# Ten 128x130 projection tiles in three split products instead of one full f32 product

**Profiler page.** How to read it: one execution, slowest core, us unless ns; L and a number is a source line. 1 busy time by engine, 2 the same in 40 slices (tenths; PEclk the granted TensorE clock), 3 DMA queues, 4 the chain that set the end, 5 groups by cost and what they waited for, 6 DMA issues and landing times.

```text
span 658.0 us, 9267 instructions; the slowest of 8 cores (644.0 to 658.0 us)
## 1 busy us (share of the span) xinstructions
PE 577.2 (88%) x3582; PEld 485.8 (74%) x3582; DVE 414.1 (63%) x924; ACT 201.3 (31%) x330; POOL 97.0 (15%) x96
## 2 busy tenths in 40 slices
PE   2769999499997979998998998889889798988996
PEld 1347888388885868776677676879889798888885
DVE  6779667888674739797895687432223244444585
ACT  4354533212310222324322334230111333332473
POOL 1532021400341012220330000000000012122300
PEclk9779999799996989898996999996989989999999
DMA  8991265301455361341421354576978758888992
GB/s 241 320 328 66 64 191 129 97 33 48 108 153 132 114 171 41 101 107 62 110 97 35 98 132 152 140 251 186 314 243 279 255 180 268 282 271 271 285 359 99
DMA packets 45164, 112.11 MB, mean 170 GB/s; under 512 B 12225, under 2 KB 19521, under 8 KB 44738
## 3 DMA queue, kind: packets, MB, share of 16 engines
q1 hardware_dynamic: 39074, 93.21, 46.6%
q10 hardware_dynamic: 6048, 18.33, 9.5%
HBM read 107.44 MB, written 2.90 MB: 168 GB/s over the span
## 4 chain that ended last, share of the span: by engine, by line
PE 50%; DVE 25%; DMA 17%; issue 3%; ACT 3%; SPq 2%; DVEq 0%; ACTq 0%
PE pA L610 9%; PE pA L656 7%; DMA w_raw<-in_w_up 7%; PE pB L656 6%; PE pX L1001 5%; DMA w_raw<-in_w_in 4%; PE pB L610 4%; DMA ada_ring<-in_ada 3%; PE pB L670 2%; PE pA L670 2%; PE pY L689 2%; DVE ada_ring L1436 2%; DVE d_s L1789 1%; PE pB L753 1%; PE pY L610 1%
## 5 line engine op out<-in xcount | busy, mean ns | idle before, releaser
L1436 DVE CUSTOM_DVE_ANT_0 ada_ring<-ada_ring,c_bc 128x1024 f32<-128x1024 f32 x34 | 40.2, 1219 | 43.9 <-DMA ada_ring<-in_ada 43.4
L610 PE MATMUL pA<-h_hi,w_hi 128*128 128x512 f32 x176 | 60.0, 422 | 4.1 <-DVE u_tile L1530 4.1
L583 POOL CAST w_hi<-w_raw 128x1024 fp32r<-128x1024 f32 x18 | 24.2, 1343 | 242.8 <-DMA w_raw<-in_w_in 242.7
L610 PE MATMUL pA<-h_hi,w_lo 128*128 128x512 f32 x176 | 55.9, 400 | 0.0
L610 PE MATMUL pA<-h_lo,w_hi 128*128 128x512 f32 x176 | 55.9, 400 | 0.0
L656 PE MATMUL pA<-h,w_raw 128*128 128x130 f32 x352 | 43.7, 277 | 8.5 <-DMA w_raw<-in_w_up 8.4
L590 POOL CAST act_hi<-f_act 128x128 fp32r<-128x128 f32 x22 | 11.5, 521 | 264.3 <-DVE f_act L1861 264.3
L656 PE MATMUL pB<-h,w_raw 128*128 128x130 f32 x352 | 45.2, 283 | 4.6 <-DVE h L1845 2.9
L656 PEld LDWEIGHTS pA<-h,w_raw 128*128 128x128 f32 x352 | 41.2, 191 | 9.9 <-issue 9.9
L585 POOL TENSOR_TENSOR w_lo<-w_raw,w_hi 128x1024 fp32r<-128x1024 f32 x18 | 47.0, 2609 | 1.4
L656 PEld LDWEIGHTS pB<-h,w_raw 128*128 128x128 f32 x352 | 42.6, 196 | 5.8 <-issue 5.8
(11 more groups left out here) (413 smaller groups left out, 1132.6 us busy)
## 6 DMA issues: line engine op xcount, KB each, us to landing
w_raw<-in_w_in SPq DMA_DIRECT2D x52, 512.0 KB, 6.2
w_raw<-in_w_up SPq DMA_DIRECT2D x44, 512.0 KB, 5.7
ada_ring<-in_ada ACTq DMA_DIRECT2D x16, 1024.0 KB, 8.3
down_raw<-in_w_down SPq DMA_DIRECT2D x22, 512.0 KB, 9.6
ada_place<-in_ada SPq DMA_DIRECT2D x7, 1024.0 KB, 24.3
w_raw<-in_w_branch SPq DMA_DIRECT2D x12, 512.0 KB, 6.1
w_raw<-in_w_out SPq DMA_DIRECT2D x8, 512.0 KB, 5.0
xT<-in_x SPq DMA_DIRECT2D x3, 1024.0 KB, 12.4
```

Of the source, the lines that this page charges most:

```text
L583: g.tensor_copy(hi_place(i), w_raw[:, u % RAW]).then_inc(s("w_hi_done"), 1)
L610: ins = mm(dst[:, hf * HALF:(hf + 1) * HALF], w[:, k, :], h[:, k, hf * HALF:(hf + 1) * HALF], start=start, stop=stop)
L1436: return v.tensor_tensor_reduce(out=tile, in0=tile, in1=c_bc[:], scale=1.0, scalar=0.0, op0=MUL, op1=ADD, accum_out=mod_raw[:, n:n + 1])
```

**Starting point.**

| | before |
|---|---|
| time, median of 3 runs | 662.28 us (662.08 to 662.43) |
| span of the profiled execution, slowest core | 658.0 us (cores 644.0 to 658.0) |
| TensorE busy | 577.2 us (88%) |
| VectorE busy | 414.1 us (63%) |
| ScalarE busy | 201.3 us (31%) |
| GpSimd busy | 97.0 us (15%), 18 weight splits among it |
| DMA | 112.11 MB, mean 170 GB/s |
| chain that ended last | TensorE 50%, VectorE 25%, DMA 17% |

**Task.**

```python
h = rms_norm(x, norm1_g[l]) * (1.0 + sc1) + sh1
proj = h @ w_in[l]
gq, gk, gv, gr, glr, su, dq, dk, dv, gates = jnp.split(proj, split_pts, axis=-1)
o_a = gla_mixer(gq, gk, gv, gr, glr, ...)       # gated linear attention, 4 heads
o_b = s5_mixer(su, ...)                          # state space
o_c = diff_attention(dq, dk, dv, ...)            # 4 heads
g_a, g_b, g_c = jnp.split(jax.nn.sigmoid(gates), 3, axis=-1)
```

**Change tried.** The ten own tiles of queries and output gates get a new kind, "N". GpSimd splits their weights as it does for the wide tiles, and TensorE computes each slice from the halves in three products over the last 130 columns of `h_hi` and `h_lo`. The 24 merge gate tiles stay as they were.

```diff
+    def own(name, col):
+        tiles.append((name, "N", [("w_in", in_tile(col), 0, KD)]))
...
     def gq(i):
-        win(("gq", i), C_GQ + i * P)
+        own(("gq", i), C_GQ + i * P)
     def gr(hd):
-        win(("gr", hd), C_GR + hd * P)
+        own(("gr", hd), C_GR + hd * P)
...
-    prefix_tiles = [n for n, t in enumerate(tiles) if t[1] == "P"]
+    split_tiles = [n for n, t in enumerate(tiles) if t[1] in ("P", "N")]
...
-        for i, n in enumerate(prefix_tiles):
+        for i, n in enumerate(split_tiles):
             u = first_unit[n]
             pool.wait_ge(w_loaded[u % RAW], 16 * (u // RAW + 1))
             if i >= HI:
-                full(pool, tiles[prefix_tiles[i - HI]][0])
+                full(pool, tiles[split_tiles[i - HI]][0])
             g.tensor_copy(hi_place(i), w_raw[:, u % RAW]).then_inc(s("w_hi_done"), 1)
             pool.wait_ge(s("w_hi_done"), i + 1)
             g.tensor_tensor(w_lo[:, u % RAW], w_raw[:, u % RAW], hi_place(i).bitcast(F32), SUB).then_inc(s("w_split"), 1)
...
+        def own_columns(name):
+
+            n, dst = number[name], start_tile(name)
+            i = split_tiles.index(n)
+            pe.wait_ge(s("w_split"), i + 1)
+            hi, lo = hi_place(i), w_lo[:, first_unit[n] % RAW]
+            for k in range(KD):
+                mm(dst[:, 0:NQ], hi[:, k, :], h_hi[:, k, Q0:T], start=(k == 0), stop=False)
+                mm(dst[:, 0:NQ], hi[:, k, :], h_lo[:, k, Q0:T], start=False, stop=False)
+                ins = mm(dst[:, 0:NQ], lo[:, k, :], h_hi[:, k, Q0:T], start=False, stop=(k == KD - 1))
+            ends(name, ins)
...
-        rows(("gq", 0), h_q)
-        rows(("gr", 0), h_q)
+        own_columns(("gq", 0))
+        own_columns(("gr", 0))
         values_T(1)
-        rows(("gr", 1), h_q)
+        own_columns(("gr", 1))
...
-        rows(("gq", 1), h_q)
+        own_columns(("gq", 1))
...
-        rows(("gr", 2), h_q)
+        own_columns(("gr", 2))
         values_T(3)
-        rows(("gr", 3), h_q)
+        own_columns(("gr", 3))
...
-        rows(("dq", 0), h_q)
+        own_columns(("dq", 0))
...
-                rows(("dq", h + 1), h_q)
+                own_columns(("dq", h + 1))
```

More of the change, by code:

```diff
@@ L167, in schedule @@
     u(3)
-    win(("dq", 0), C_DQ)
+    own(("dq", 0), C_DQ)
     aux(("PT", 1), ("K", 1))
@@ L176, in schedule @@
         if h < DH - 1:
-            win(("dq", h + 1), C_DQ + (h + 1) * P)
+            own(("dq", h + 1), C_DQ + (h + 1) * P)
     for n in range(3 * KD):
@@ L619, in with_hi @@
                 return
-            product(slots[n][0], hi_place(prefix_tiles.index(n)), h_hi, k, start=(k == 0))
+            product(slots[n][0], hi_place(split_tiles.index(n)), h_hi, k, start=(k == 0))
             product(slots[n][0], w_lo[:, first_unit[n] % RAW], h_hi, k)
@@ L625, in with_lo @@
             n = number[name]
-            w = lr_w if name == "lr" else hi_place(prefix_tiles.index(n))
+            w = lr_w if name == "lr" else hi_place(split_tiles.index(n))
             ins = product(slots[n][0], w, h_lo, k, stop=(k == KD - 1))
@@ L638, in window @@
             start_tile(name)
-            pe.wait_ge(s("w_split"), prefix_tiles.index(number[name]) + 1)
+            pe.wait_ge(s("w_split"), split_tiles.index(number[name]) + 1)
             for k in range(KD):
```

**Effect.** Run time went up by 2.6%.

The kernel became slower: the ratio of its time to that of the kernel before is 1.0261, 95% interval 1.0195 to 1.0328, which is 17 us on 662.3. (Three of its five executions had one die at a lower clock and are left out; the other two took 679.0 and 681.5 us.) The profiled execution took 679.01 us, and its slowest core, core 6, spans 676.8 us. Rows of the kernel after are from that core.

What follows compares the result with a forecast made beforehand. The prediction took a chain passing between TensorE and VectorE to set the end. It added about +1 us for TensorE's own tiles and +4 for VectorE under splits to 662.3, about 667 us, range 660.5 to 680 us.

Steps and rivals of the forecast that it cites:

- +1 us of TensorE: Own tiles on the chain, about 108 to 400 us: 24 split products replacing 16 instructions, -0.6 to +2.4 us, about +1.
- +4 us of VectorE standing still under GpSimd's splits: Ten more splits of 3.5 us on GpSimd: each can cost VectorE 1.8 us and more; about +4 us.
- worse case: Split products of only 130 columns run much slower than 512, at twice a tile's cost or more: 680 us and above, one in eight.
- A split product: In an own tile on TensorE: held at its weights, 70 to 92 ns each, 1.7 to 2.2 us a tile.
- Six tiles on the chain: About six of the ten own tiles lie on the TensorE-VectorE chain: -0.6 to +2.4 us, about +1.
- four of ten: Splits for the second GLA queries near 123 us and about three others hit chain work, about 1 to 2 us each.
- the tiny copies near 123 us: VectorE work cited as slowed: sixteen tiny copies beside two splits took 7.55 us; second GLA query splits fall near 123 us.
- The splits in the attention stage: No separate size for this stage; splits other than the about four on chain work were said to fall into waits.

**Why the prediction was right in direction and too small.**

The prediction was +5 us (667 us, with a range to 680), from +1 us of TensorE and +4 us of VectorE standing still under GpSimd's splits. Measured were +17 us. Both mechanisms were right, but both terms were far too small, and the low clock of TensorE in the attention stage was no term at all. That the time still fell into the range rests on a worse case drawn for another reason.

**Main cause.** Two costs in two stages. First, the new weight splits on GpSimd hold up VectorE in the GLA stage: with the splits alone, and the float32 products as before, the kernel took 2.0% longer, and the first state-space states began at 188.4 us instead of 173.7. Second, the three products of 130 columns a slice lengthen the attention stage, mostly because TensorE spends more of it at the low clock: with these products alone and no new split it took 199.1 us instead of 189.6 (and 187.9 in a second profile of the kernel before), the whole kernel 1.7% longer. In the changed kernel the first states came 12.6 us later and the attention stage took 9.4 us more.

**A split product was put at 70 to 92 ns, a tile at -0.1 to +0.4 us.** It takes 111 ns at full clock, a tile 2.67 us for 1.79, +0.9 us. The bound was drawn from products of 17 columns and transposes of 64. Its 92 ns is a mean: by the starts of its own rows the four instructions with 128-row weights took 0.55 us, 137 ns each, and the eight with 64-row weights 69 ns each, so the ones with full weights lay above 111 ns and not below it. That the columns don't set the pace was right: 256 columns take 120 ns, 130 columns 111. That the weights do is likely: with 64 weight columns and 128 moving ones an instruction took 59 ns. The Trainium skill, "TensorE: Matmul & The Clock Gate", section "LDWEIGHTS (loading the stationary operand)", gives the columns of the weights over 1.2 as nanoseconds, by which 128 columns are an estimated 107 ns; this trace agrees at full clock, at 111 ns; at the low clock a product started every 213 ns. So three split products of 128-column weights were not cheaper than the two instructions of a float32 product, which also take 111 to 112 ns each.

**Six tiles on the chain were put at +1 us in all.** At the measured length six would be 6 x 0.9 = 5 us. With the products alone the first states came only 0.7 us later, though four GLA tiles lie before them: they went into a wait of TensorE for VectorE there, 8.5 us before and 6.7 us then (core 6). The four attention queries are an estimated 3.5 us of the 9.4 that their stage gained.

**The clock had no term.** The rest of the attention stage's gain goes with the low clock, not with waiting: TensorE was idle for 12.9 us of the stage before and 11.1 us after, while its mean clock fell from 0.95 to 0.91. Three kernels with 130-column split products for the attention queries had 199.0, 199.1 and 199.8 us there, at a granted clock of 0.90 to 0.91; two with the same number of products over 256 columns had 194.1 and 192.9 us at 0.94; three with float32 products 187.9 to 189.6 us at 0.95. A product that is 8 ns longer at full clock made the stage about 6 us shorter. With 256 columns and no new splits the whole kernel took 1.004 times the kernel before, with 130 columns 1.017 times, each beside the kernel before in its own sitting. Why the clock stays low for longer with 130 columns is open.

**The splits were put at 1 to 2 us for four of ten, +4 us in all.** This is the larger miss: with the splits alone the first states came 14.7 us later. The mechanism was as described: four rows of VectorE work that took 5.96 us took 12.93 us beside three splits. Wrong was where it bites. The forecast looked at the tiny copies near 123 us; over the eight cores these took 1.4 to 7.6 us before the change and 4.3 to 4.5 us after, so its 7.55 us was the row of one core. What hurt were the splits of the first query and gate tiles, which start as soon as their weights land, near 90 us, long before TensorE wants them, while VectorE is on the way to the first GLA keys. TensorE then waits 4.9 us where it had not waited, and again 4.3 us at 177 us. Between the two its clock stands at 0.50 for some 20 us, but beyond what the splits alone cost that shows in no time: the product before which TensorE stood idle for 8.5 us in the kernel before started at 135.7 us, and at 136.2 us with the splits alone, where the clock was back by 120 us (medians of the cores; 128.5 us before).

**The splits in the attention stage fell into waits,** as the forecast assumed for most of them: with the splits alone this stage took 188.4 us.

**The chance that 130 columns run at a much lower rate** (one in eight, 680 us and above) was drawn for another reason than the one that made the time nearly 680. At full clock a product of 130 columns took 111 ns and one of 256 columns 120 ns, so narrow ones have no lower rate of their own. That this chance stretched the range to 680 us, and so over the measured time, was luck.

Open: the stage ends are 23.6 us apart at the end of attention and the totals 17. The part behind it took about 5 us less than in the first profile of the kernel before, but a second profile of that kernel was as short there, so it isn't shown that the change gives anything back. The two halves of the change cost 2.0% and 1.7% alone and 2.6% together. Up to the end of the attention stage they nearly add up: the splits alone moved this end by 13.7 us, the products alone by 12.6, both together by 23.6. Most of what the total lacks lies behind that stage.

**What to carry to other kernels.**

At 128-column weights and 130 columns an instruction costs the same 111 ns in a split product and in a float32 one, and 24 are more than 16. Whether a wider moving side turns this into a gain, no run here tests. Weight splits aren't free just because GpSimd has time for them: look for what VectorE does at the moment when the weights land, not when they are used. A new wait isn't always an added one either, so look also for the old waits that it replaces. And a stage in which TensorE waits no longer than before can still lose time to its clock, so compare the granted clock of the stage, not only the idle time.

**What was not expected of the hardware.**

- TensorE, busy without a gap, stayed at 1.2 GHz for over 20 us (255.3 to 277 us on core 3, with only the attention queries changed), through products of 17 columns, one tile of 130-column split products, and the transposes and scores behind it. With wider and slower products in that tile the clock came back sooner: the attention stage's mean was 0.94 with 256 columns, 0.90 to 0.91 with 130.
- At 1.2 GHz a split product starts every 213 ns with 130 columns and also with 256, at 2.4 GHz every 111 and 120 ns.
